# A two-layer decoder step in float32: matmuls on float32 operands as they are, one ring of four weight chunks, sums over eight table blocks, and a gates' table stored by half tile

## The chip, the cores and the metric

The kernel runs on one core of one Trainium2 chip. Times are device microseconds (us) for one launch.

## The reference, cut to what matters

N = 520 tokens (512 of a prompt and 8 of eight decode requests) of width 1024 go through two layers. Layer 0 mixes with a gated convolution and a forgetting attention, layer 1 with a chunked spatial gate. After each comes the same channel mixer over 16384 experts:

```python
q = (xf @ wq).reshape(n, 8, 2, 128)
s = jnp.einsum('nhpd,hpkd->nhpk', q, keys)       # 8 heads x 2 halves x 128 keys
...                                             # top 16 of each half, top 16 of the 256 sums: 128 experts per token
hi = jax.nn.gelu(jnp.einsum('bed,bd->be', jnp.take(u_tab, ei, axis=0), xi))
y  = jnp.einsum('be,bed->bd', gi * hi, jnp.take(v_tab, ei, axis=0))
```

Every sublayer ends in `x <- LayerNorm(alpha * x + sublayer(x))`. All arrays are float32.

## The kernel before

Activations lie transposed: a tile `[128, 8, 520]` holds the model width on 8 x 128 rows and the tokens along the free axis. A matmul streams one half of the tokens, 260 columns.

**Experts as dense tables.** Nothing is gathered. The first table computes gelu(u_e x) for all 16384 experts, one chunk of 128 experts at a time (128 chunks per layer), and stores each `hid` of 128 x 520 to DRAM. A second DRAM array, `gates`, gets for each expert and token the gate or zero. It is built while the first table runs: for 104 tokens at a time (5 tiles) DVE ranks the scores, writes one-hot rows `oh1`, `oh2` for four tokens (a group; 26 per tile, 130 per layer), PE multiplies them (line 1434, four matmuls) and ACT copies the result to `gst` (line 710); 52 tokens (13 groups) fill half a tile's buffer, which SP stores in four pieces of 832 KB (`store_gates`). Then the second table reads `hl` (hidden) and `gc` (gates) back, multiplies them to `wt`, and adds v_e^T wt over the experts into `res`.

**Three passes.** A weight chunk `[128, 8*128]` is loaded to `wraw` (two slots). ACT copies it to `whi` in the type float32r (line 570), and `wlo = wraw - whi` is formed by DVE (line 816), or by POOL while the first table runs (line 547). The activations are split into `xh` and `xl` the same way (lines 603, 588, 828). `chunk` (line 1241) then issues 8 x 3 x 2 = 48 matmuls: whi xh, whi xl, wlo xh, for each of 8 blocks and 2 halves. 344 such chunks run: 24 (input projection, "ab"), 8 ("wo"), 16 ("wq0"), 128 (first table), 16 ("inc"), 8 ("woc"), 16 ("wq1"), 128. The second table works by groups of four blocks (GROUP = 4, 32 groups a layer): eight output blocks per group, 24 matmuls each (line 1499), then DVE adds the sum to `res` (line 1064). `vraw`, `vhi`, `vlo` have four slots, and `wt` is split into `wth` and `wtl`.

**Order.** Each engine's program is written out by hand. PLAN gives how many pairs of chunks run with no gate group, one, or two behind each chunk: (6,0,0), (0,11,1), (0,11,1), (0,9,2), (0,9,2), (0,1,6), and 5 pairs at the end with none (TAIL), during which the last gates are stored and read back. At a change of tile PE transposes the picks (line 1484) and forms the next scores (line 1453, 16 matmuls). SP issues nearly every DMA in one order: chunk loads, `hid` stores, gates' stores. POOL's queue carries the keys, half of the cached pages, some outputs.

**Norms.** The mean is a matmul with a constant matrix in plain float32 (`mean_block`, line 1275, two matmuls per block), the variance likewise (line 1284). Scores, one-hots and transposes are plain float32 matmuls too.

Of the kernel before, what the change touches and what calls it, by code (L numbers as in the profile page):

```python
# [9 lines left out]
F32 = mybir.dt.float32  # L23
F32R = mybir.dt.float32r
U32 = mybir.dt.uint32
I32 = mybir.dt.int32
ALU = mybir.AluOpType
# [3 lines left out]
P = 128  # L31
# [22 lines left out]
GROUP = 4  # L54
NG = 128 // GROUP


PLAN = [(6, 0, 0), (0, 11, 1), (0, 11, 1), (0, 9, 2), (0, 9, 2), (0, 1, 6)]
TAIL = 5
GROUPS = TT // SUB  # L60
EXP_AT = 17
RANK_PARTS = 48
RANK_IN = 22
PIECES = 4
assert (sum(map(sum, PLAN)) + TAIL) * 2 == P and len(PLAN) == NT + 1
assert all(2 * one + 4 * two == GROUPS for _, one, two in PLAN[1:])
# [4 lines left out]
N_AB, N_WO, N_WQ, N_U, N_INC = 24, 8, 16, 128, 16  # L71
C_AB = 0
C_WO0 = C_AB + N_AB
C_WQ = [C_WO0 + N_WO, 0]
C_U = [C_WQ[0] + N_WQ, 0]
C_INC = C_U[0] + N_U
C_WOC = C_INC + N_INC
C_WQ[1] = C_WOC + N_WO
C_U[1] = C_WQ[1] + N_WQ

# [6 lines left out]

# [15 lines left out]

class Steps:
# [24 lines left out]
def trunk(nc, i, o):  # L129
    with ExitStack() as ctx:  # L130
        used = [nc.sbuf_base + (-nc.sbuf_base) % 64]

        def place(name, shape, dtype, at=None):

            n = int(np.prod(shape[1:])) * 4
            if at is None:
                at = used[0]
                used[0] += (n + 31) // 32 * 32
            return nc.alloc_sbuf_tensor_at(name, list(shape), dtype, offset=at)


# [4 lines left out]
        at_xh = used[0]  # L146
        xh = place("xh", [P, KB, N], F32R)
        xl = place("xl", [P, KB, N], F32R)
        res = place("res", [P, KB, N], F32)
        wraw = place("wraw", [P, 2, KB * P], F32)  # L150
        whi = place("whi", [P, 2, KB * P], F32R)
        wlo = place("wlo", [P, 2, KB * P], F32R)
# [7 lines left out]

        kv = place("kv", [P, 2, PAGES * 512], F32, at_xh)
# [17 lines left out]

# [3 lines left out]
        lfc = place("lfc", [P, PAGES, DEC, HEADS], F32)  # L183
        later = place("later", [P, PAGES, DEC, HEADS], F32, at_xt + 0)
        lfn = place("lfn", [HEADS, BH], F32, at_xt + 13312)
        ps = place("ps", [BH, PAGES * PAGE], F32, at_xt + 2048)
        psd = place("psd", [BH, BH], F32, at_xt + 13568)
        sm = place("sm", [BH, 8], F32)
        ptp = place("ptp", [P, PAGES, 96], F32, at_xt + 10240)
        om = place("om", [P, 2, 512], F32, at_xt + 6144)  # L190
        t3 = place("t3", [P, AB, DEC], F32)
        assert used[0] <= nc.sbuf_usable_end, used[0]

        used[0] = phase
        scores = place("scores", [P, NPAIR, P], F32, at_xt)
        keys = place("keys", [P, NPAIR, P], F32, at_xt + 8192)
        eq = place("eq", [P, HJ, TOPK], F32, at_ln)
        q_t = place("q_t", [P, NPAIR, N], F32)
# [13 lines left out]
        choice_end = used[0]  # L212

        used[0] = phase
        vraw = place("vraw", [P, 4, GROUP * P], F32)
        vhi = place("vhi", [P, 4, GROUP * P], F32R)
        vlo = place("vlo", [P, 4, GROUP * P], F32R)
        wth = place("wth", [P, 2, GROUP, N], F32R)
        wtl = place("wtl", [P, 2, GROUP, N], F32R)
        gc = place("gc", [P, GROUP, N], F32)  # L220
        hl = place("hl", [P, GROUP, N], F32)
        wt = place("wt", [P, 2, N], F32)

        hid = place("hid", [P, 2, N], F32, max(used[0], choice_end))
        used[0] = max(used[0], choice_end) + 2 * 4 * N
        assert used[0] <= nc.sbuf_usable_end, used[0]
# [9 lines left out]
        gates = [nc.dram_tensor(f"gates{n}", (P, P, N), F32, kind="Internal").ap() for n in range(DEPTH)]  # L236

        hidden = [nc.dram_tensor(f"hidden{n}", (P, P, N), F32, kind="Internal").ap() for n in range(DEPTH)]

        pstr = ctx.enter_context(nc.psum_tensor("pstr", [P, 2, 2, 512], F32))  # L240
# [4 lines left out]

# [6 lines left out]
        w_in = [sem(f"w_in{n}") for n in range(2)]  # L252
        kv_in = [[sem(f"kv_in{n}{half}") for half in range(2)] for n in range(2)]
        v_in = [sem(f"v_in{n}") for n in range(4)]
        g_in = [sem(f"g_in{n}") for n in range(4)]
        h_out = [sem(f"h_out{n}") for n in range(2)]
        h_in = [sem(f"h_in{n}") for n in range(GROUP)]
# [6 lines left out]
        w_hi = sem("w_hi")  # L264
        w_lo = sem("w_lo")
        u_lo = sem("u_lo")
        chunk_done = sem("chunk_done")
        chunk_taken = sem("chunk_taken")
        x_hi = sem("x_hi")
        x_lo = sem("x_lo")  # L270
# [71 lines left out]
        def lo_ready(e, first, pair, slot):  # L342


            by_pool = P - 2
            if first in C_U and (not isinstance(pair, int) or pair > 0):
                e.wait_ge(u_lo, pair * 2 + (C_U.index(first) * by_pool + slot - 1))
            else:
                e.wait_ge(w_lo, pair * 2 + (first + slot + 1 - (by_pool if first > C_U[0] else 0)))

        def load_cached(e, b, slot, table, used_before):

# [17 lines left out]

        @block.sync
        def _(e):
            for dst, src in ((xt[:], i["xt"]), (wf[:], i["wf"]), (vec[:], i["vec"]), (cst[:], i["cst"])):
                e.dma_start(dst, src).then_inc(setup_in, 16)

            def load_chunk(before, pair, slot, src):

                if before is not None:  # L380
                    lo_ready(e, *before, slot)
                e.dma_start(wraw[:, slot, :], src.rearrange("a p k c -> p (a k c)")).then_inc(w_in[slot], 16)

            def load_stage(first, count, table, row0, before, done=0):
                if not done:
                    for slot in range(2):
                        load_chunk(before, first // 2, slot, table[row0 + slot:row0 + slot + 1])
                if count == 2:
                    return
                with e.Fori(1, count // 2) as p:  # L390
                    for slot in range(2):
                        load_chunk((first, p - 1), p + first // 2, slot, table[bass.ds(p * 2 + (row0 + slot), 1)])

            def load_v(layer, g, v):

                at = g * 8 + (layer * NG * 8 + v)
                if v >= 4 or layer or not isinstance(g, int) or g > 0:
                    e.wait_ge(v_lo, at - 3)
                e.dma_start(vraw[:, v % 4, :], i["v"][bass.ds(at, 1)].rearrange("a p c -> p (a c)")).then_inc(v_in[v % 4], 16)

            def peer_tables(layer):
                subs = GH // SUB
                base = C_U[layer]

                def load_u(pair):
                    before = (C_WQ[layer], N_WQ // 2 - 1) if isinstance(pair, int) and pair == 0 else (base, pair - 1)
                    for slot in range(2):
                        load_chunk(before, pair + base // 2, slot, i["u"][bass.ds(pair * 2 + (layer * P + slot), 1)])

                def store_h(pair):  # L410

                    for slot in range(2):
                        e.wait_ge(chunk_taken, pair * 2 + (base + slot + 1))
                        e.dma_start(hidden[layer][bass.ds(pair * 2 + slot, 1)].rearrange("a p n -> p (a n)"),
                                    hid[:, slot, :]).then_inc(h_out[slot], 16)

                def store_gates(half, part):

                    n = P // PIECES
                    e.wait_ge(gate_taken, (half + 1 + layer * NT * 2) * subs)  # L420
                    e.dma_start(gates[layer][part * n:(part + 1) * n, :, half * GH:(half + 1) * GH].rearrange("a b n -> b a n"),
                                gst[:, half % 2, part * n:(part + 1) * n, :]).then_inc(gates_out[half % 2], 16)

                def load_h(g, j):
                    at = g * GROUP + (layer * P + j)
                    if layer or not isinstance(g, int) or g > 0:
                        e.wait_ge(g_used, at - 3)
                    e.dma_start(hl[:, j, :], hidden[layer][bass.ds(g * GROUP + j, 1)].rearrange("a p n -> p (a n)")).then_inc(h_in[j], 16)
                    e.dma_start(gc[:, j, :], gates[layer][bass.ds(g * GROUP + j, 1)].rearrange("a p n -> p (a n)")).then_inc(g_in[j], 16)

                load_u(0)
                store = {}
                start = 0
                for w, (zero, one, two) in enumerate(PLAN):
                    if w:
# [1212 lines left out]
```

## Time and profile before

| | |
|---|---|
| time, median of 3 runs | 4361.48 us (4360.32 to 4365.89) |
| profiled execution, first to last instruction | 4402.0 us |
| PE busy / DVE / ACT / POOL | 4151.5 / 2675.8 / 1465.7 / 765.7 us |
| bytes moved, mean rate | 633.66 MB, 144 GB/s |
| packets under 512 B | 359736 of 582347 |

The profile gives for its own execution the span alone; the median of the timed runs lies 40.5 us below it. PE counts as busy from the start of a matmul to its modelled end, and matmuls overlap in the pipe, so the busy share is no measure of its rate: start-to-start times are. A plain float32 matmul appears as two records of MATMUL (and two of LDWEIGHTS), a float32r one as one. "xN" counts records.

### The profile page before, as it was taken

To read this page: it belongs to the slowest core of one execution; us is meant where nothing else is said; L and a number is where in the kernel's file an instruction comes from. 1 tells how busy PE (TensorE), PEld (TensorE's weight loads), DVE (VectorE), ACT (ScalarE), POOL (GpSimd) and SP (SyncE) were. 2 spreads that over 40 slices of the span, in tenths; PEclk is the share of its full clock that TensorE was granted. 3 is DMA by queue.
4 is the path that set the end of the run, shared out by engine and by line. 5 is a ranking of instruction groups with operands and counts; after the bars stand their busy time and mean duration, and the time that the engine had idled before them with its cause. 6 is when DMAs were issued, how large, how long until landed. Compare 5 with 4: busy or idle time off the path is not lost.

```text
span 4402.0 us, 85855 instructions
## 1 busy us (share of the span) xinstructions
PE 4151.5 (94%) x32404; PEld 3973.3 (90%) x32404; DVE 2675.8 (61%) x5472; ACT 1465.7 (33%) x2084; POOL 765.7 (17%) x430
## 2 busy tenths in 40 slices
PE   8889999999898899999999999999999989999998
PEld 8635899989898899999999789999999889999998
DVE  2332368787786266666653336868787626666665
ACT  3221333434434322222224233433343432222223
POOL 4111123333232300000001012333333320000000
PEclk9989999999999999999999799999999999999999
DMA  4444235766777955555542023576696786555553
GB/s 120 131 128 139 77 113 133 145 132 139 141 139 137 182 183 184 183 184 184 183 134 74 28 77 113 135 144 135 141 147 146 132 174 193 182 182 183 184 184 112
DMA packets 582347, 633.66 MB, mean 144 GB/s; under 512 B 359736, under 2 KB 359864, under 8 KB 581584
## 3 DMA queue, kind: packets, MB, share of 16 engines
q1 hardware_dynamic: 573760, 608.77, 55.0%
q0 software_dynamic: 8464, 23.38, 1.8%
q8 instruction: 62, 1.02, 0.1%
q14 instruction: 61, 0.50, 0.0%
HBM read 491.36 MB, written 140.66 MB: 144 GB/s over the span
## 4 chain that ended last, share of the span: by engine, by line
PE 49%; issue 39%; POOL 8%; ACT 2%; DVE 2%; DMA 1%; POOLq 0%; SPq 0%; ACTq 0%; DVEq 0%
PE aux L1499 33%; PE pstr L1241 9%; POOL wlo L547 8%; PE pstr L1366 1%; PE pstr L1386 1%; PE aux L1284 1%; PE pstr L1339 1%; PE aux L1546 1%; PE aux L1545 0%; PE aux L1275 0%; DVE rstd L847 0%; PE aux L1319 0%; PE aux L1329 0%; ACT xt L604 0%; PE pstr L1275 0%
## 5 line engine op out<-in xcount | busy, mean ns | idle before, releaser
L1241 PE MATMUL pstr<-xh,whi 128*128 128x260 f32 x5504 | 1155.3, 292 | 114.1 <-POOL wlo L547 86.4
L1241 PE MATMUL pstr<-xh,wlo 128*128 128x260 f32 x5504 | 1124.2, 286 | 0.0
L1241 PE MATMUL pstr<-xl,whi 128*128 128x260 f32 x5504 | 1122.6, 286 | 0.0
L1241 PEld LDWEIGHTS pstr<-xh,whi 128*128 128x128 f32 x5504 | 868.7, 193 | 124.8 <-issue 85.5
L547 POOL TENSOR_TENSOR wlo<-wraw,whi 128x1024 fp32r<-128x1024 f32 x252 | 633.4, 2515 | 1460.6 <-ACT whi L570 1459.1
L1241 PEld LDWEIGHTS pstr<-xl,whi 128*128 128x128 f32 x5504 | 867.6, 193 | 0.0
L1241 PEld LDWEIGHTS pstr<-xh,wlo 128*128 128x128 f32 x5504 | 864.9, 192 | 0.0
L1499 PE MATMUL aux<-wth,vhi 128*128 128x260 f32 x4096 | 827.0, 283 | 7.5 <-DVE res L1064 7.5
L1499 PE MATMUL aux<-wth,vlo 128*128 128x260 f32 x4096 | 826.8, 284 | 0.0
L1499 PE MATMUL aux<-wtl,vhi 128*128 128x260 f32 x4096 | 825.5, 283 | 0.0
L1499 PEld LDWEIGHTS aux<-wth,vhi 128*128 128x128 f32 x4096 | 633.4, 189 | 8.5 <-DVE vlo L1043 7.9
L1199 DVE TENSOR_SCALAR oh<-cst,pickt 128x128 f32<-128x128 f32 x1040 | 637.7, 674 | 0.0
L1499 PEld LDWEIGHTS aux<-wth,vlo 128*128 128x128 f32 x4096 | 632.8, 189 | 0.0
L1499 PEld LDWEIGHTS aux<-wtl,vhi 128*128 128x128 f32 x4096 | 631.2, 189 | 0.0
L1043 DVE TENSOR_TENSOR vlo<-vraw,vhi 128x512 fp32r<-128x512 f32 x512 | 352.1, 688 | 308.9 <-ACT vhi L757 308.9
L764 ACT ACTIVATE wth<-wt 128x520 fp32r<-128x520 f32 x256 | 163.2, 638 | 1025.0 <-DVE wt L1052 1025.0
L696 ACT ACTIVATE hid<-pstr 128x520 f32<-128x520 f32 x256 | 156.5, 611 | 1038.5 <-PE pstr L1241 794.0
L1064 DVE TENSOR_TENSOR res<-res,aux 128x520 f32<-128x520 f32 x512 | 354.6, 693 | 209.1 <-PE aux L1499 209.1
L1196 DVE TENSOR_TENSOR oh<-cst,pickt 128x512 f32<-128x512 f32 x260 | 201.2, 774 | 395.5 <-PE aux L1434 318.3
L570 ACT ACTIVATE whi<-wraw 128x1024 fp32r<-128x1024 f32 x344 | 361.5, 1051 | 122.4 <-PE pstr L1241 86.7
L1434 PE MATMUL aux<-oh,oh 128*128 128x128 f32 x2080 | 282.1, 284 | 41.1 <-ACT gst L710 27.7
L710 ACT ACTIVATE gst<-aux 128x512 f32<-128x512 f32 x260 | 312.7, 1240 | 15.1 <-PE aux L1434 14.9
(194 smaller groups left out, 2906.5 us busy)
## 6 DMA issues: line engine op xcount, KB each, us to landing
wraw<-in_u SPq DMA_DIRECT2D x256, 512.0 KB, 3.8
vraw<-in_v SPq DMA_DIRECT2D x512, 256.0 KB, 2.9
hidden<-hid SPq DMA_DIRECT2D x256, 260.0 KB, 2.2
gates<-gst SPq DMA_DIRECT2D x80, 832.0 KB, 18.5
hl<-hidden SPq DMA_DIRECT2D x256, 260.0 KB, 2.7
gc<-gates SPq DMA_DIRECT2D x256, 260.0 KB, 3.9
wraw<-in_w SPq DMA_DIRECT2D x88, 512.0 KB, 3.5
kv<-in_ck SPq DMA_DIRECT2D x32, 256.0 KB, 3.1
```

Of the source, the lines that this page charges most:

```text
L547: e.tensor_tensor(wlo[:, slot, :], wraw[:, slot, :], whi[:, slot, :].bitcast(F32), ALU.subtract).then_inc(u_lo, 1)
L570: e.activation(whi[:, slot, :], wraw[:, slot, :], ACT.Copy).then_inc(w_hi, 1)
L696: e.activation(halves(hid[:, slot, :]), pstr[:, slot, :, 0:HALF], ACT.Gelu_apprx_tanh).then_inc(chunk_taken, 1)
L710: e.activation(gst[:, half % 2, :, n % subs * SUB:(n % subs + 1) * SUB].rearrange("p a n -> p n a"), aux[:, n % 2, :].rearrange("p (n a) - ...
L764: e.activation(wth[:, par, j, :], wt[:, j % 2, :], ACT.Copy).then_inc(wt_hi, 1)
L1043: e.tensor_tensor(vlo[:, v % 4, :], vraw[:, v % 4, :], vhi[:, v % 4, :].bitcast(F32), ALU.subtract).then_inc(v_lo, 1)
L1064: e.tensor_tensor(r, r, aux[:, 2 * (v % 2):2 * (v % 2) + 2, 0:HALF], ALU.add).then_inc(v_taken, 1)
L1196: e.tensor_tensor(oh2[:, slot], spread(c(IOTA), 1, shape), spread(pickt[:, 1, at:at + SUB], 2, shape), ALU.is_equal).then_inc(oh_ready, 1)
L1199: e.tensor_scalar(oh1[:, slot, r, :], c(IOTA), pickt[:, 0, at + r:at + r + 1], pickt[:, 2, at + r:at + r + 1], ALU.is_equal, ALU.mult).the ...
L1241: mm = e.matmul(pstr[:, slot, h, 0:HALF], w[:, slot, k * P:(k + 1) * P], x[:, k, h * HALF:(h + 1) * HALF], start=k == 0 and w is whi and x ...
L1434: mm = e.matmul(aux[:, slot, r * P:(r + 1) * P], oh2[:, slot, r, :], oh1[:, slot, r, :], start=True, stop=True)
L1499: mm = e.matmul(aux[:, 2 * (v % 2) + h, 0:HALF], w[:, v % 4, j * P:(j + 1) * P], x[:, par, j, h * HALF:(h + 1) * HALF], start=j == 0 and w ...
```

## The change

All rounding and subtracting goes: `xh`, `xl`, `whi`, `wlo`, `vhi`, `vlo`, `wth`, `wtl` and the instructions that fill them. Weights of both kinds pass through one ring of four 512 KB slots that PE reads directly; SP refills a slot once PE is done with it. Both tables use the same `chunk` and the same PSUM tile `acc`.

```diff
-                    for w, x in ((whi, xh), (whi, xl), (wlo, xh)):
-                        for h in range(2):
-                            mm = e.matmul(pstr[:, slot, h, 0:HALF], w[:, slot, k * P:(k + 1) * P],
-                                          x[:, k, h * HALF:(h + 1) * HALF],
-                                          start=k == 0 and w is whi and x is xh, stop=k == KB - 1 and w is wlo)
+                    for h in range(2):
+                        mm = e.matmul(acc[:, slot % 2, h, 0:HALF], ring[:, slot, k * P:(k + 1) * P],
+                                      operand[:, k, h * HALF:(h + 1) * HALF], start=k == 0, stop=k == KB - 1)
```

The second table sums eight blocks per output block: GROUP = 8, 16 groups a layer, 128 chunks of 16 matmuls where there were 256 steps of 24; DVE adds to `res` 128 times instead of 256.

```diff
+            def load(n, slot, src, fresh=False):
+                if not fresh:
+                    e.wait_ge(chunk_done, n - (RING - 1))
+                e.dma_start(ring[:, slot, :], src.rearrange("a p k c -> p (a k c)")).then_inc(w_in[slot], 16)
...
-PLAN = [(6, 0, 0), (0, 11, 1), (0, 11, 1), (0, 9, 2), (0, 9, 2), (0, 1, 6)]
-TAIL = 5
+WINDOWS = [[0] * 20] + [[1] * 20 + [1, 1, 2, 2]] * 4 + [[3] * 8 + [2, 0, 0, 0]]
```

WINDOWS counts gate groups behind each single chunk: 20 chunks without, four tiles of 24 chunks, then three groups behind each of 8 chunks, two behind the next, and three chunks with none. `hid` gets four slots instead of two.

The gates' array is ordered by half tile, so that a partition's row of a store is 32 x 52 floats (6656 B) in one run, where it was runs of 52 floats (208 B). POOL's queue reads it back, one load of 8 blocks into `gc0` or `gc1` in runs of 8 x 52 floats (1664 B); DVE multiplies in place into `hl`, four pieces per group.

```diff
-        gates = [nc.dram_tensor(f"gates{n}", (P, P, N), F32, kind="Internal").ap() for n in range(DEPTH)]
+        gates = [nc.dram_tensor(f"gates{n}", (2 * NT, P, P, GH), F32, kind="Internal").ap() for n in range(DEPTH)]
...
+                for m in range(N_U):
+                    if m + RING < N_U:
+                        load_u(m + RING)
+                    else:
+                        load_v(m + RING - N_U, m % RING)
+                    store_h(m)
+                    for half, end in enumerate(HALF_ENDS):
+                        if half < 2 * NT - 1 and end < m <= end + PIECES:
+                            store_gates(half, m - end - 1)
+                        elif half == 2 * NT - 1 and m == end + 1:
+                            for part in range(PIECES):
+                                store_gates(half, part)
...
+                for par in range(2):
+                    e.wait_ge(gates_out[par], 16 * PIECES * NT * (layer + 1))
+
+                def load_gates(g, par):
+                    if layer or not isinstance(g, int) or g >= 2:
+                        e.wait_ge(wt_ready, g * 4 + (layer * NG * 4 - 4))
+                    e.dma_start(gc[par][:], gates[layer][:, :, bass.ds(g * GROUP, GROUP), :].rearrange("h p a n -> p h a n")
+                                ).then_inc(g_in[par], 16)
```

At the start SP loads `xt`, then four weight chunks, and only then `wf`, `vec` and `cst`, for which PE's first matmul waits; POOL's queue loads one request's cached keys there too (2 MB). After a norm PE waits for each block of `xt` itself (`ln_out`) instead of for its low part.

## Rows read from the trace of the kernel before

**Rows 1.** The page: busy time by engine, then the chain by engine and line.

```profile
PE 4151.5 (94%) x32404; PEld 3973.3 (90%) x32404; DVE 2675.8 (61%) x5472; ACT 1465.7 (33%) x2084; POOL 765.7 (17%) x430
...
PE 49%; issue 39%; POOL 8%; ACT 2%; DVE 2%; DMA 1%; POOLq 0%; SPq 0%; ACTq 0%; DVEq 0%
```

**Rows 2.** Stretches by stage: start:end, length, busy (records) by engine, PE clock, DMA, GB/s.

```profile
0.00:21.91 21.91, 9.37 (x33) 3.28 (x33) 8.93 (x12) 7.50 (x11) 7.55 (x17) 1.00 0.59 168
21.91:160.40 138.49, 138.49 (x1153) 138.44 (x1152) 33.17 (x30) 38.90 (x50) 41.98 (x64) 1.00 0.34 100
...
401.98:454.01 52.03, 52.03 (x406) 51.44 (x406) 16.64 (x20) 9.63 (x11) 0.00 (x0) 0.97 0.24 71
454.01:473.57 19.56, 10.61 (x46) 7.62 (x45) 13.02 (x16) 10.58 (x15) 0.75 (x1) 0.94 0.09 28
473.57:570.77 97.20, 95.73 (x768) 94.36 (x768) 28.18 (x27) 32.30 (x43) 13.26 (x9) 0.98 0.30 91
...
575.29:1546.76 971.47, 901.48 (x7330) 896.71 (x7329) 694.62 (x1700) 370.99 (x428) 318.65 (x126) 0.96 0.70 141
1546.76:2294.68 747.92, 744.18 (x6166) 743.41 (x6165) 482.88 (x757) 214.63 (x381) 0.00 (x0) 1.00 0.56 179
...
2314.49:2416.00 101.51, 99.52 (x789) 97.61 (x789) 28.17 (x27) 42.56 (x51) 12.67 (x8) 0.98 0.24 75
...
2664.90:3628.62 963.72, 897.64 (x7331) 893.01 (x7329) 685.06 (x1700) 370.64 (x428) 314.79 (x126) 0.96 0.71 142
```

**Rows 3.** The same view, inside the first table of layer 0.

```profile
586.89:638.79 51.90, 51.90 (x435) 51.90 (x433) 45.81 (x137) 16.86 (x21) 23.05 (x9) 1.00 0.45 139
655.99:715.57 59.58, 59.58 (x507) 59.58 (x506) 53.50 (x163) 24.10 (x28) 22.21 (x9) 1.00 0.35 111
1417.38:1462.46 45.08, 45.08 (x387) 45.08 (x386) 30.61 (x62) 20.91 (x23) 14.74 (x6) 1.00 0.95 143
638.79:649.36 10.57, 9.76 (x85) 9.53 (x84) 2.71 (x2) 5.10 (x8) 4.74 (x2) 1.00 0.40 141
812.95:825.69 12.74, 11.58 (x102) 11.35 (x101) 6.54 (x15) 7.91 (x11) 4.84 (x2) 1.00 0.38 107
```

**Rows 4.** PE in order of time at a block of the mean: start, us, instruction, records.

```profile
420.88 1.04 PE L1275 MATMUL aux<-res,cst 128*128 128x260 f32 x4
```

**Rows 5.** Line 1275 alone: duration min/median/max in ns, then first and last start.

```profile
L1275 PE MATMUL pstr<-res,cst x64: 381/382/383, 2275.9 to 4379.1; 128*128 128x260 f32 x64
```

**Rows 6.** Who waited for whom, the whole span: us in total, times, longest.

```profile
ACT hid L696 <- DMA hidden<-hid: 244.3, 26, 14.1
...
PE pstr L1241 <- POOL wlo L547: 86.4, 22, 6.4
```

**Rows 7.** DVE in order of time with POOL's subtraction beside it, then without.

```profile
1439.92 3.21 DVE L1199 TENSOR_SCALAR oh<-cst,pickt 128x128 f32<-128x128 f32 x4
1443.05 0.68 DVE L1196 TENSOR_TENSOR oh<-cst,pickt 128x512 f32<-128x512 f32 x1
1443.65 1.10 DVE L1199 TENSOR_SCALAR oh<-cst,pickt 128x128 f32<-128x128 f32 x4
```

**Rows 8.** Groups of instructions: busy, mean ns, idle before them.

```profile
L710 ACT ACTIVATE gst<-aux 128x512 f32<-128x512 f32 x260 | 312.7, 1240 | 15.1 <-PE aux L1434 14.9
```

**Rows 9.** DMA issues: tile, queue, count, KB each, median us from issue to landing.

```profile
wraw<-in_u SPq DMA_DIRECT2D x256, 512.0 KB, 3.8
...
gates<-gst SPq DMA_DIRECT2D x80, 832.0 KB, 18.5
...
gc<-gates SPq DMA_DIRECT2D x256, 260.0 KB, 3.9
...
xt<-in_xt SPq DMA_DIRECT2D x1, 2080.0 KB, 7.6
...
keys<-in_keys POOLq DMA_DIRECT2D x2, 1024.0 KB, 6.9
...
lfc<-in_clf POOLq DMA_DIRECT2D x64, 4.0 KB, 2.0
```

More of the change, by code:

```diff
@@ L53 @@
 SUB = 4
-GROUP = 4
-NG = 128 // GROUP
-PLAN = [(6, 0, 0), (0, 11, 1), (0, 11, 1), (0, 9, 2), (0, 9, 2), (0, 1, 6)]
-TAIL = 5
 GROUPS = TT // SUB
-EXP_AT = 17
+HALF_GROUPS = GH // SUB
+GROUP = 8
+NG = P // GROUP
+RING = 4
+HID = 4
+PIECES = 4
 RANK_PARTS = 48
[L63 to L66, printed above, removed]
+RANK_IN = 24
+EXP_AT = 22
 NEG = -3.0e38
 SCALE = HD ** -0.5
[L71 to L79, printed above, removed]
+N_AB, N_WO, N_WQ, N_U, N_V, N_INC = 24, 8, 16, 128, 128, 16
+STAGES = ("ab", "wo", "wq0", "u0", "v0", "inc", "woc", "wq1", "u1", "v1")
+SIZES = dict(zip(STAGES, (N_AB, N_WO, N_WQ, N_U, N_V, N_INC, N_WO, N_WQ, N_U, N_V)))
+FIRST = {s: sum(SIZES[x] for x in STAGES[:n]) for n, s in enumerate(STAGES)}
+BY_DVE = ("wo", "v0", "woc", "v1")
+TAKEN_BEFORE = {s: sum(SIZES[x] for x in STAGES[:n] if (x in BY_DVE) == (s in BY_DVE)) for n, s in enumerate(STAGES)}
+WINDOWS = [[0] * 20] + [[1] * 20 + [1, 1, 2, 2]] * 4 + [[3] * 8 + [2, 0, 0, 0]]
+STARTS = [sum(map(len, WINDOWS[:w])) for w in range(NT + 1)]
+assert len(WINDOWS) == NT + 1 and sum(map(len, WINDOWS)) == N_U and all(sum(w) == GROUPS for w in WINDOWS[1:])
+EXP_FIRST = 16
 SMP = {"operands": 0, "bias": 1, "keys": 2, "max": 17, "exp": 19, "norm": 19, "turn": 20, "turned": 20, "values": 21}
@@ L101, with half_ends @@
 N_VEC = 112
+def half_ends():
+    ends, groups = [], 0
+    for w, window in enumerate(WINDOWS):
+        for c, count in enumerate(window):
+            groups += count
+            while groups >= (len(ends) + 1) * HALF_GROUPS and len(ends) < 2 * NT:
+                ends.append(STARTS[w] + c)
+    return ends
+HALF_ENDS = half_ends()
 class Steps:
@@ L340, in ca, with wait_taken @@
             return cab[0:rows, at:at + P]
[L342 to L349, printed above, removed]
+        def wait_taken(e, stage, index):
+            e.wait_ge(dve_taken if stage in BY_DVE else act_taken, index + (TAKEN_BEFORE[stage] + 1))
         def load_cached(e, b, slot, table, used_before):
@@ L394, in load_v @@
[L394 to L399, printed above, removed]
-            def peer_tables(layer):
[L402 to L415, printed above, removed]
+            e.dma_start(xt[:], i["xt"]).then_inc(setup_in, 16)
@@ new lines, in load, with load_stage @@
+            def load(n, slot, src, fresh=False):
+                if not fresh:
+                    e.wait_ge(chunk_done, n - (RING - 1))
+                e.dma_start(ring[:, slot, :], src.rearrange("a p k c -> p (a k c)")).then_inc(w_in[slot], 16)
+            def load_stage(stage, table, row0, start=0):
+                with e.Fori(start // RING, SIZES[stage] // RING) as q:
+                    for slot in range(RING):
+                        load(q * RING + (FIRST[stage] + slot), slot, table[bass.ds(q * RING + (row0 + slot), 1)])
@@ new lines, in _ @@
+            for slot in range(RING):
+                load(slot, slot, i["w"][slot:slot + 1], fresh=True)
+            for dst, src in ((wf[:], i["wf"]), (vec[:], i["vec"]), (cst[:], i["cst"])):
+                e.dma_start(dst, src).then_inc(setup_in, 16)
+            load_stage("ab", i["w"], 0, RING)
+            for slot in range(RING):
+                load(FIRST["wo"] + slot, slot, i["w"][N_AB + slot:N_AB + slot + 1])
+            e.wait_ge(pages_in, 16)
+            load_cached(e, 0, 0, i["ck"], None)
@@ new lines, in _, with load_u, load_v, store_h @@
+            load_cache(e, 0)
+            load_stage("wo", i["w"], 24, RING)
+            load_stage("wq0", i["w"], 32)
+            def peer_tables(layer):
+                u, v = FIRST[f"u{layer}"], FIRST[f"v{layer}"]
+                def load_u(m):
+                    load(u + m, m % RING, i["u"][layer * P + m:layer * P + m + 1])
+                def load_v(at, slot):
+                    load(v + at, slot, i["v"][bass.ds(at + layer * NG * KB, 1)])
+                def store_h(m):
+                    wait_taken(e, f"u{layer}", m)
+                    e.dma_start(hidden[layer][m // GROUP, :, m % GROUP, :], hid[:, m % HID, :]).then_inc(h_out[m % HID], 16)
@@ L431, in peer_tables @@
[L431 to L435, printed above, removed]
-                        done = next(r for r in range(one + two) if 2 * (r + 1) + 2 * max(0, r + 1 - one) >= subs)
-                        for part in range(PIECES):
-                            store.setdefault(start + done + 1 + part // 2, []).append((2 * w - 2, part))
-                            store.setdefault(start + one + two + part // 2, []).append((2 * w - 1, part))
-                    start += zero + one + two
@@ L463, in peer_tables @@
-                for slot in range(2):
-                    e.wait_ge(h_out[slot], 16 * (P // 2) * (layer + 1))
-                def period(g, more):
-                    for v in range(8):
-                        if not (isinstance(g, int) and g == 0 and v < 4):
-                            load_v(layer, g, v)
-                        if more and v % 2 == 0:
-                            load_h(g + 1, v // 2)
-                period(0, True)
-                with e.Fori(1, NG - 1) as g:
-                    period(g, True)
@@ new lines, in peer_tables, with period @@
+                for slot in range(HID):
+                    e.wait_ge(h_out[slot], 16 * (N_U // HID) * (layer + 1))
+                def period(g, par, more=True, last=False):
+                    for at in range(KB):
+                        if not (last and at >= KB - RING):
+                            load_v(g * KB + (at + RING), at % RING)
+                        if more and at < 4:
+                            if at == 0:
+                                e.wait_ge(chunk_done, g * KB + (v + 1))
+                            load_h(g + 1, at, 1 - par)
@@ L490, in _ @@
+            load_stage("woc", i["w"], 64)
+            load_stage("wq1", i["w"], 72)
             peer_tables(1)
@@ L715, in gate_exponentials @@
                     e.activation(bv[0:TT, :, :], bv[0:TT, :, :], ACT.Exp).then_inc(gate_exp, 1)
-                pair = 0
-                for w, (zero, one, two) in enumerate(PLAN):
+                for w, window in enumerate(WINDOWS):
                     tt = w + layer * NT
@@ L1082, in peer @@
[L1082 to L1092 removed]
+                v = FIRST[f"v{layer}"]
@@ new lines, in take_v, with period @@
+                def take_v(g, at):
+                    e.wait_ge(chunk_done, g * KB + (v + at + 1))
+                    if not (isinstance(g, int) and g == 0):
+                        e.wait_ge(dve_taken, g * KB + (TAKEN_BEFORE[f"v{layer}"] + at - 7))
+                    r = halves(res[:, at, :])
+                    e.tensor_tensor(r, r, acc[:, at % 2, :, 0:HALF], ALU.add).then_inc(dve_taken, 1)
+                def period(g, par, more=True):
+                    for at in range(KB):
+                        if more and at >= 4:
+                            gated(g + 1, at - 4, 1 - par)
+                        take_v(g, at)
@@ L1436, in gate_group @@
                     mm.then_inc(gate_done, 1)
-                def first_table(pair):
-                    for slot in range(2):
-                        chunk(C_U[layer], pair, slot)
-                pair = 0
-                for w, (zero, one, two) in enumerate(PLAN):
+                for w, window in enumerate(WINDOWS):
                     tt = w + layer * NT
```

622 lines of the change are left out of this document (203 added, 419 removed).

## The prediction, made before the changed kernel was run

> **What bounds the kernel now.** I read the page's busy times and chain first [rows 1]: PE is busy 94% of the span and PE with "issue" (time in which PE waited for nothing that is shown) makes 88% of the chain; no other engine is above 61%. So PE's stream is the bound nearly everywhere, and the question is what one chunk costs on PE. I then cut the span into stages [rows 2]. The reader is to see that the input projection takes 138.49 us for 24 chunks, 5.77 us each, with PE never idle, and the second table 747.92 us at clock 1.00: neither waits for anyone. The first table differs: inside it nine bare chunks take 51.90 us (5.77 each), nine with one gate group 59.58 (6.62 each), six with two groups 45.08 (7.51 each) [rows 3], so a group costs 0.85 to 0.89, say 0.87. A change of tile costs 10.57 - 5.77 = 4.8 the first time and 12.74 - 7.51 = 5.2 later [rows 3]. Built from these the stage would be 128 x 5.77 + 130 x 0.87 + (4.8 + 3 x 5.2 + 1, the last change forming no scores) = 738.6 + 113.1 + 21.4 = 873 us, and it took 971.47 and 963.72 [rows 2]. About 98 and 91 us a layer are stalls: PE waits for POOL's `wlo` (86.4 us in both layers), which hangs behind ACT, which waits for `hid` to be stored (244.3 us) [rows 6]; and the clock there is 0.96 [rows 2].
>
> **The price of a chunk.** 48 rounded matmuls become 16 native ones. The kernel before has native matmuls of the very shape, 128x260, in the mean: four records (two matmuls) take 1.04 us in all and one lasts 0.382 [rows 4, 5], so they start (1.04 - 0.382)/3 = 0.219 us apart, and the 64 records stand for 32 matmuls (2 layers x 8 blocks x 2 halves). One native matmul is 0.438 us; three rounded ones are 3 x 5.77/48 = 0.361. A chunk becomes 32 x 0.219 = 7.02 us, up 1.25 (22%). Fresh weights for every record do not add to that: the one-hot matmuls change weights at each of 8 records and need only 0.87/8 = 0.109 us [rows 3], half of 0.219. Bounds: below, 260 columns at 2.4 GHz (clock 1.00) give 0.108 a stream, two streams 0.217; above, two records at the rounded spacing, 2 x 0.120 = 0.240. I take 0.219, the row of the same shape.
>
> The Trainium skill ("FP8 and Floating Point Precision", TensorE Precision Notes) says that true FP32 takes four passes through the array. The trace agrees in the count: 0.438 us is four times 0.109. If a pass cost as much as a rounded one does here (0.120), a chunk would be 7.69 us and the time would come to about 5380 us by that reading; the row of the mean is nearer, and decides.
>
> **Part by part, against the profiled execution (4402.0 us).**
> - Start. `cst` lands behind four chunks (2 MB) more on SP's queue, and 2 MB of cached keys come on POOL's. `xt`, as large, landed after 7.6 us, 5.6 net of the 2 that even one of 4 KB needs [rows 9]. Bounds 0 (hidden under the first matmuls) and 15; I take +8.
> - Input projection: 24 x 7.02 - 138.5 = +30. "wo", "woc": 8 chunks each, +10 each. "wq0", "wq1": 16 x 7.02 = 112.3 against 97.2, +15 each; their 4.9 us above 16 x 5.77 (PE behind the two ACT copies per block) goes, since now one copy of 0.8 stands against 0.88 of matmul per block. "inc": 112.3 + 5.2 for six blocks of the mean - 101.5 = +16. Sum +96.
> - Three norm-to-chunk handovers: PE waits for the first `xt` block and no longer for its low part, -1.5 each, -4.5. Attention and the spatial gate are left as they are: their own chains of small steps set them; cost or gain within 5.
> - First table: 128 x 7.02 + 113.1 + 21.4 = 1033.1. The last window puts three groups behind a chunk over two PSUM and one-hot slots. The third's one-hots start when the first is multiplied (0.87) and take 0.68 + 1.10 - overlap, 1.7 us [rows 7], and 0.1 to be noticed, so it starts at 2.7 and not 1.74: 8 x 0.95 = 7.6. Total 1040.7, that is +69 and +77. The stalls go because nothing stands between ring and PE, a slot is refilled three chunks (21 us) ahead against 3.8 for a load [rows 9], and `hid` has four slots. DVE was held by POOL's subtraction (3.21 us for four one-hots against 1.10 without [rows 7]); without it a group costs it 1.7 us of 7.9. ACT pays 1.24 per group [rows 8]. Neither is near PE. If some stalls stay, up to 20 a layer.
> - Handover to the second table. TAIL hid it under ten chunks, and PE went on without a gap. Now the last group sits behind chunk 124 and its half tile is stored only after chunk 125, for SP first waits to refill the ring and to store `hid`. From the end of chunk 125: about 1.5 until issued, four stores of 832 KB, POOL's wake-up 1, a load of 2080 KB, a first product of 1.4, against two chunks (14.0) left. No row has stores of 6656 B runs: bounds are the 832 KB at the rate of `xt` (2.2 each, 11 in all with the latency) and the present 18.5 each (74). For the load: 7.6 as `xt`, or 8 x 1.9 + 2 = 17 as `gc` in 2080 B runs [rows 9]. I take 13.6 (a chunk's rate: 512 KB in 3.8 - 2) and 13.8 (twice `keys`, the row on POOL's queue). Stall 1.5 + 13.6 + 1 + 13.8 + 1.4 - 14.0 = 17, with 1 for a lowered clock 18 a layer, +36. Ends: 9 and about 92.
>
> The Trainium skill ("DMA: Bandwidth & Descriptors", Anatomy of one DMA) fits a DMA by 2.0 us plus its bytes over 436 GB/s; by that fit `xt` needs 6.9, the trace has 7.6, and the handover would stall PE some 6 us instead of 17, the sum 22 us lower.
>
> - Second table: 128 x 7.02 = 898.6 plus what the stage has now beyond its matmuls, 747.9 - 738.6 = 9.3: 907.9, +160 each, +320. The DVE adds and products, 8 x 0.7 + 4 x 1.4 in 56 us, hide under chunks; the next group's load is asked for a whole group ahead. If that cover were gone, see rival B.
>
> Sum: 8 + 96 - 4.5 + 69 + 77 + 36 + 320 = +601, a profiled span near 5003. The timed runs of before lie 40.5 below its profile. If that is a constant share, the time is 4957; if it lies in the stalls of the first table, which now go, it is near 5003. I take 4975.
>
> **The rivals.**
> A. *Not slower.* The native record streams its operand fewer times when weights change than where the mean uses one constant. For it: the span's difference is all one number, and the mean is the only native matmul of 260 columns in a tight row. Against: the one-hot records, fresh weights each, take 0.109 for 128 columns, which is again two streams. It decides from a record of 0.219 - 601/(600 x 32) = 0.188 us down. With three streams in two records (0.179 each, 5.74 a chunk) the time is 4975 - 600 x 1.28 = 4207.
> B. *The second table waits for its gates.* A group has 56 us. If a load with 1664 B runs on POOL's queue went at the rate of the 208 B stores (832 KB in 18.5), it would take 46, beside 8 chunk loads of 1.6 and the hidden's 6: 65 us, and 30 or so groups lose 9 each: 5245. For it: the queue carried only small loads before. Against: `gc` with 2080 B runs lands 260 KB in 3.9.
> C. *The handover is at its long end* (stores keep 18.5 each): +75 a layer, 5125.
> D. *More comes back than I count* (attention starts with its pages loaded, the handover at its short end, fewer stalls in timed runs): down to 4900.
>
> **Chances.** Forecast 82%, D below 4925 6%, A 3% (of it 1% near no change), B 4%, C 5%. The range for 8 in 10 is 4925 to 5040: below, handover 9, no cost at the start and the proportional 40; above, no 40 and 20 us more of stall. B and C lie outside. A measurement here tells 0.2% (9 us) from no change; slower by more than that 97%, within 1%, faster 2%.
>
> **What would show it.** In the changed profile: line `acc<-ring` with 32 records a chunk 0.219 apart and stages of 168, 62, 112 us; the first table near 1041 with no wait of PE in the first windows; a wait of PE for `hl` or DVE of about 17 us before the second table; that table near 908 at clock 1.00; POOL nearly idle. It is wrong if a chunk is not near 7.0 us, or if PE idles inside either table.

## The result and the profile after

The changed kernel takes 5001.32 us (median of 4 runs, 5000.82 to 5004.6) where the one before takes 4363.68 (median of 4): 1.1465 times as long (95% interval 1.1448 to 1.1482). Forecast were 4975 us, 4925 to 5040. The profiled span is 4999.2 us.

The same view by stage as [rows 2], of the changed kernel. In order: start, "ab", attention, "wo", "wq0", first table, the gap between the tables, second table (all of layer 0), "inc", and the two tables of layer 1.

```profile
0.00:33.54 33.54, 9.54 (x33) 3.34 (x33) 2.04 (x2) 1.28 (x1) 12.84 (x26) 1.00 0.63 204
33.54:201.96 168.42, 168.42 (x769) 145.83 (x768) 4.15 (x6) 17.08 (x27) 40.81 (x62) 1.00 0.28 79
201.96:444.37 242.41, 209.30 (x664) 83.90 (x663) 85.71 (x281) 50.79 (x145) 34.46 (x61) 0.87 0.56 142
444.37:506.63 62.26, 62.26 (x278) 53.68 (x278) 5.06 (x8) 0.00 (x0) 0.00 (x0) 0.97 0.19 60
524.67:639.94 115.27, 115.27 (x512) 99.22 (x512) 4.53 (x6) 14.23 (x22) 12.75 (x9) 0.97 0.25 78
644.54:1686.13 1041.59, 1032.41 (x5281) 910.43 (x5279) 480.38 (x1690) 260.99 (x295) 0.00 (x0) 1.00 0.44 132
1686.13:1699.16 13.03, 0.17 (x2) 0.04 (x1) 1.39 (x2) 0.60 (x1) 1.93 (x2) 0.70 0.97 334
1699.16:2604.15 904.99, 904.99 (x4116) 784.09 (x4117) 160.74 (x190) 0.00 (x0) 13.31 (x14) 1.00 0.43 143
2622.47:2741.13 118.66, 118.66 (x533) 102.54 (x534) 5.67 (x7) 24.49 (x30) 12.94 (x8) 0.98 0.22 67
...
3014.99:4056.58 1041.59, 1032.41 (x5281) 910.43 (x5279) 480.34 (x1690) 261.03 (x295) 0.00 (x0) 1.00 0.43 131
4069.61:4973.81 904.20, 904.20 (x4116) 783.55 (x4117) 160.75 (x190) 0.00 (x0) 13.30 (x14) 1.00 0.43 142
```

"ab" has 768 records where it had 1152 and takes 168.42 us where it took 138.49: 7.02 us a chunk, 0.219 a record. Two thirds as many records need 22% more time. The second table is PE without a gap at clock 1.00, and takes 157 us more. The page's busy line says the same of the span: PE is busy 97% instead of 94%, and what was taken from DVE, ACT and POOL was work that ran beside it.

```profile
PE 4848.5 (97%) x22804; PEld 4113.0 (82%) x22804; DVE 1468.9 (29%) x4180; ACT 703.7 (14%) x924; POOL 159.1 (3%) x210
```

Inside the first table, answering to [rows 3]: 18 chunks without gate groups, 22 with one each, 8 with three each.

```profile
651.56:777.79 126.23, 126.23 (x577) 109.44 (x576) 46.25 (x170) 13.75 (x21) 0.00 (x0) 1.00 0.41 113
788.75:962.70 173.95, 173.95 (x883) 153.42 (x882) 84.26 (x313) 39.85 (x44) 0.00 (x0) 1.00 0.40 116
1569.26:1656.29 87.03, 79.69 (x450) 70.70 (x449) 40.92 (x124) 33.50 (x34) 0.00 (x0) 1.00 0.43 138
```

That is 7.01, 7.91 and 10.88 us a chunk: a group costs 0.89, and three of them 3.87 instead of 2.68, PE idle for about 1 us of it. DMA issues of the same page, answering to [rows 9]:

```profile
gates<-gst SPq DMA_DIRECT2D x80, 832.0 KB, 5.9
...
gc<-gates POOLq DMA_DIRECT2D x32, 2080.0 KB, 9.2
```

Differences of the two profiles by stage, against the terms of the prediction:

| | forecast | measured |
|---|---|---|
| start | +8 | +11.6 |
| "ab" | +30 | +29.9 |
| "wo", "woc" | +20 | +21.5 |
| "wq0", "wq1", "inc" | +46 | +51.7 |
| three norms | -4.5 | -4.5 |
| first tables | +69, +77 | +70.1, +77.9 |
| gaps between the tables | +36 | +26.1 |
| second tables | +320 | +313.2 |
| attention, spatial gate | within 5 | +0.8, -1.3 |
| span | +601 | +597.2 |

### The profile page after: what moved, and what is told of

It reads as the page before. It is cut to its first block, busy times and chain, and to the rows that moved or that the text cites. A ratio compares the mean times of both kernels' runs of the same rounds, so it can differ in the third digit from the quotient of the medians.

```text
span 4999.2 us, 57331 instructions
## 1 busy us (share of the span) xinstructions
PE 4848.5 (97%) x22804; PEld 4113.0 (82%) x22804; DVE 1468.9 (29%) x4180; ACT 703.7 (14%) x924; POOL 159.1 (3%) x210
## 4 chain that ended last, share of the span: by engine, by line
PE 95%; DVE 1%; ACT 1%; DMA 1%; issue 1%; SPq 0%; POOLq 0%; POOL 0%; ACTq 0%; DVEq 0%
PE acc L1004 84%; PE aux L1196 4%; PE acc L1122 1%; PE acc L1140 1%; PE aux L1037 1%; PE aux L1209 1%; PE aux L1044 1%; PE acc L1098 0%; PE aux L1272 0%; PE aux L1271 0%; DMA gc<-gates 0%; DMA cst<-in_cst 0%; DVE rstd L658 0%; PE aux L1079 0%; DVE oh L964 0%
## 5 line engine op out<-in xcount | busy, mean ns | idle before, releaser
L1004 PE MATMUL acc<-xt,ring 128*128 128x260 f32 x10496 | 2344.1, 383 | 17.9 <-ACT xt L519 17.9
L1004 PEld LDWEIGHTS acc<-xt,ring 128*128 128x128 f32 x10496 | 1982.0, 191 | 314.7 <-issue 19.4
L1004 PE MATMUL acc<-hl,ring 128*128 128x260 f32 x8192 | 1802.4, 383 | 25.7 <-DVE hl L838 25.7
L1004 PEld LDWEIGHTS acc<-hl,ring 128*128 128x128 f32 x8192 | 1559.7, 190 | 266.8 <-issue 26.5
L846 DVE TENSOR_TENSOR res<-res,acc 128x520 f32<-128x520 f32 x256 | 178.2, 696 | 1488.1 <-PE acc L1004 1488.1
L591 ACT ACTIVATE hid<-acc 128x520 f32<-128x520 f32 x256 | 154.8, 605 | 1480.8 <-PE acc L1004 1480.8
L1196 PEld LDWEIGHTS aux<-oh,oh 128*128 128x128 f32 x2080 | 266.4, 192 | 30.0 <-DVE oh L964 17.7
L964 DVE TENSOR_SCALAR oh<-cst,pickt 128x128 f32<-128x128 f32 x1040 | 288.6, 341 | 0.0
L838 DVE TENSOR_TENSOR hl<-hl,gc 128x1040 f32<-128x1040 f32 x128 | 157.4, 1234 | 78.5 <-DMA gc<-gates 78.5
L1122 PE MATMUL acc<-kv,qd 128*64 128x512 f32 x128 | 62.5, 634 | 0.0
```

What stands on the lines that cost most here:

```text
L591: e.activation(halves(hid[:, slot, :]), acc[:, slot % 2, :, 0:HALF], ACT.Gelu_apprx_tanh).then_inc(act_taken, 1)
L838: e.tensor_tensor(w, w, gc[par][:, :, 2 * piece:2 * piece + 2, :].rearrange("p h j n -> p j h n"), ALU.mult).then_inc(wt_ready, 1)
L846: e.tensor_tensor(r, r, acc[:, at % 2, :, 0:HALF], ALU.add).then_inc(dve_taken, 1)
L964: e.tensor_scalar(oh1[:, slot, r, :], c(IOTA), pickt[:, 0, at + r:at + r + 1], pickt[:, 2, at + r:at + r + 1], ALU.is_equal, ALU.mult).the ...
L1004: mm = e.matmul(acc[:, slot % 2, h, 0:HALF], ring[:, slot, k * P:(k + 1) * P], operand[:, k, h * HALF:(h + 1) * HALF], start=k == 0, stop= ...
L1122: mm = e.matmul(cached[0:BH, half, :].rearrange("p (g c) -> p g c", g=4), qd[:, b, k, :], pages[:, :, k * P:(k + 1) * P], start=False, sto ...
```

## The experiments

A stage table agrees easily with a sum built from it. The runs ask whether the native records alone make the step, and what the rest of the change does. The kernel before was run again beside each of the three groups of runs, each on another chip: it took 4424, 4436 and 4429 us there, so ratios and not differences to 4364 are compared. On which chip the first comparison ran is not known. Where two variants of different groups are subtracted below, this scatter of 0.3% (12 us) of the kernel before is to be kept in mind.

**Native records on the kernel before, everything else kept.**

```diff
-                    for w, x in ((whi, xh), (whi, xl), (wlo, xh)):
-                        for h in range(2):
-                            mm = e.matmul(pstr[:, slot, h, 0:HALF], w[:, slot, k * P:(k + 1) * P],
-                                          x[:, k, h * HALF:(h + 1) * HALF],
+                    for h in range(2):
+                        mm = e.matmul(pstr[:, slot, h, 0:HALF], whi[:, slot, k * P:(k + 1) * P].bitcast(F32),
+                                      xh[:, k, h * HALF:(h + 1) * HALF].bitcast(F32), start=k == 0, stop=k == KB - 1)
...
```

> The kernel before with one part of the change alone: each three rounded matmuls become one native float32 matmul on the high parts (whi and xh, vhi and wth); every rounding, subtraction, load, store and wait stays, and the low parts' share of the sums is left out. Theory: 600 chunks times 1.25 = +750 from the native records, less the first table's stalls, which a chunk longer by 1.25 us (128 a layer) lets the 208 B stores hide in part: 5000 to 5130 where before is 4436. Rival (the native record costs more or less than 0.219 with fresh weights in this order): a chunk away from 7.0 us in the profile, 4700 or 5300.

Measured: 5033.42 us, 1.1362 times before (1.133 to 1.1394). "ab", first and second table of layer 0:

```profile
21.85:190.27 168.42, 168.42 (x769) 145.84 (x768) 33.60 (x30) 38.83 (x50) 42.51 (x64) 1.00 0.27 82
634.39:1705.35 1070.96, 1041.59 (x5281) 916.92 (x5280) 682.16 (x1700) 371.76 (x427) 308.57 (x126) 0.99 0.64 128
1705.35:2611.92 906.57, 904.02 (x4117) 783.13 (x4116) 493.89 (x757) 214.06 (x381) 0.00 (x0) 1.00 0.47 147
```

"ab" is the changed kernel's to the hundredth, though ACT rounds and DVE subtracts beside it. The matmuls alone bring the whole slowdown; the removal of all rounding, the ring and the new layout together only take it from 5033 to 5004, on other chips. The step is 604 us here and not 750, since part of the longer chunks fills old stalls: the first table keeps 36 us above the 1034.7 that the same matmuls take in a kernel without stalls (below), where the kernel before had 98.

**The gates' array by half tile, alone.**

```diff
-        gc = place("gc", [P, GROUP, N], F32)
+        gc = [place(f"gc{n}", [P, 2 * NT, GROUP, GH], F32) for n in range(2)]
...
-                    e.dma_start(gates[layer][part * n:(part + 1) * n, :, half * GH:(half + 1) * GH].rearrange("a b n -> b a n"),
+                    e.dma_start(gates[layer][half, :, part * n:(part + 1) * n, :],
```

> The kernel before with one part of the change alone: the gates' array ordered by half tile (6656 B runs in the store; read back per group of four blocks in runs of 832 B). Theory (the 208 B stores hold up SP's queue, so hid and the next chunk come late, ACT and POOL after them): the stalls of the first table, 98 and 91 us in the profile, mostly go, 4363 becomes 4190 to 4250. Rival (the stalls come from POOL's subtraction and DVE holding each other up): 4330 to 4365.

Beside the order of the array this edit changes how it is read back, by groups of four blocks into two buffers. Measured: 4264.42 us, 0.9638 (0.9616 to 0.966). The 4190 to 4250 were meant for a kernel before of 4363, that is 0.960 to 0.974 of it, so the theory holds, with a remainder. Tables of layer 0:

```profile
574.46:1473.69 899.23, 877.28 (x7330) 874.46 (x7329) 694.90 (x1700) 371.99 (x428) 320.01 (x126) 0.99 0.46 154
1473.69:2221.03 747.34, 744.09 (x6165) 743.31 (x6164) 483.22 (x757) 214.88 (x381) 0.00 (x0) 1.00 0.56 177
```

899 where [rows 2] have 971 and the sum without stalls 873. The second table takes 747 as before, so the new reading back gives nothing, and the gain is the store's. The waits and SP's issues of the stores (ns, min/median/max) show the way it works, before and then here:

```profile
ACT hid L696 <- DMA hidden<-hid: 244.3, 26, 14.1
L421 SPq DMA_DIRECT2D gates<-gst x80: 427/3400/11885, 746.0 to 3575.8; - x80
...
ACT hid L708 <- DMA hidden<-hid: 14.3, 2, 7.5
L421 SPq DMA_DIRECT2D gates<-gst x80: 426/432/2686, 745.1 to 3449.8; - x80
```

With 208 B runs SP is held for 3.4 us by a store in the median and for up to 11.9, and cannot issue what comes behind; with long runs it is held for 0.43. PE's wait for POOL's `wlo` falls from 86.4 us to 10.3. POOL's subtraction is still there, so it was not what made most of the stalls.

**A third slot for `hid` on top.**

```diff
-        hid = place("hid", [P, 2, N], F32, max(used[0], choice_end))
+        hid = place("hid", [P, 3, N], F32, max(used[0], choice_end))
```

> As the half-tile gates alone, and hid with three slots instead of two. Theory: what the shorter stores leave of the waits for hid goes, 0 to 30 us below that kernel. Rival (hid was only held by the long stores): no difference to it within 5 us.

Measured: 4262.51 us, 0.9634 (0.9613 to 0.9655), the same as without. The rival holds: with short stores two slots were enough.

**Even windows on top of that.**

```diff
-PLAN = [(6, 0, 0), (0, 11, 1), (0, 11, 1), (0, 9, 2), (0, 9, 2), (0, 1, 6)]
-TAIL = 5
+PLAN = [(6, 0, 0), (0, 11, 1), (0, 11, 1), (0, 11, 1), (0, 11, 1), (0, 1, 6)]
+TAIL = 3
...
-                    if pair == P // 2 - 3:
+                    if pair == P // 2 - 2:
```

> The kernel before with half-tile gates, three hid slots, and the five tiles' windows evened out: (0,11,1) four times, then (0,1,6) and three pairs at the end instead of five. Theory (what is left of the stalls, 26 us a layer, sits where two groups follow a chunk while DVE ranks): 15 to 30 us below the kernel with half-tile gates and three hid slots, that is 0.961 to 0.965 times... of the kernel before less 0.4 to 0.7%. Rival (the shorter end no longer hides the last half tile): no gain, or up to 20 us slower than that kernel.

Measured: 4221.38 us, 0.952 (0.9501 to 0.954), 41 us less than with the old windows, in another group of runs: more than forecast.

```profile
575.75:1452.30 876.55, 867.60 (x7330) 865.93 (x7329) 698.85 (x1700) 371.44 (x428) 320.06 (x126) 1.00 0.47 157
1452.30:2199.52 747.22, 744.00 (x6166) 743.22 (x6164) 482.95 (x757) 214.87 (x381) 0.00 (x0) 1.00 0.56 178
```

876.55 against the 873 worked out from single chunks: the first table has next to no stalls left, and the 23 us to 899, twice, are about the step in time. PE's wait for the one-hots, 23.9 us with the old windows, is gone. This kernel beats both others, with three rounded passes.

**Native records on that kernel.**

> The same edit on the kernel with half-tile gates, three hid slots and even windows (4221 us), which has no stalls to hide: theory 4221 + 750 = 4971, 4960 to 4985, so that the matmuls alone make the step. Rival (the gain of 4221 over 4436 is lost when PE is slower, or part of the +750 hides): under 4940.

Measured: 4965.10 us, 1.1214 times before (1.1186 to 1.1242), against 0.952 without the edit.

```profile
22.85:191.28 168.43, 168.43 (x769) 146.20 (x768) 32.77 (x29) 38.80 (x50) 41.54 (x63) 1.00 0.27 82
636.88:1671.59 1034.71, 1030.42 (x5281) 911.84 (x5280) 693.24 (x1700) 370.81 (x427) 312.79 (x126) 1.00 0.38 133
1671.59:2576.54 904.95, 902.33 (x4117) 783.66 (x4116) 494.10 (x757) 214.06 (x381) 0.00 (x0) 1.00 0.47 146
```

+743.7 us in time, for 600 x 1.25 = 750 expected, with the two kernels in different groups of runs. It is the price of the native records without stalls around them. The kernel is also 39 us faster than the changed one (5004, on another chip), which has less to do on every other engine: in layer 0 that one has a gap of 13.0 us which this one lacks, a first table 6.9 longer and a start 10.7 longer, and the second tables are equal.

**Three rounded matmuls in the changed kernel.**

```diff
-                    for h in range(2):
-                        mm = e.matmul(acc[:, slot % 2, h, 0:HALF], ring[:, slot, k * P:(k + 1) * P],
-                                      operand[:, k, h * HALF:(h + 1) * HALF], start=k == 0, stop=k == KB - 1)
+                    for n_pass in range(PASSES):
+                        for h in range(2):
+                            mm = e.matmul(acc[:, slot % 2, h, 0:HALF], wr[:],
+                                          xr[:, 0, h * HALF:(h + 1) * HALF],
...
```

> The changed kernel with each native matmul replaced by three float32r matmuls of the same size on one fixed rounded block (the chunk loads, waits and everything else stay; the sums are no longer the model's). Theory (the slowdown is the price of native records, 0.438 us a matmul against 3 x 0.120): a chunk of 48 records takes 5.77 us instead of 7.02, 600 chunks give 5001 - 750 = 4251 us, 4235 to 4275, with the stall before the second table 2 or 3 us longer. Rival (the ring, the waits on it or the new order cost PE time): less than two thirds of that comes back, 4500 us or more.

Measured: 4220.71 us (4210.01 to 4239.57), 0.9547 (0.951 to 0.9584): 30 us below the forecast of 4251 and outside its range (4235 to 4275), so the size was off; but all of the 750 comes back and the rival (4500 or more) falls. "ab" is as forecast; the two second tables, of equal work, differ by 18 us:

```profile
31.64:170.01 138.37, 138.37 (x1153) 138.29 (x1152) 4.15 (x6) 17.12 (x27) 41.30 (x63) 1.00 0.31 96
...
1473.36:2216.57 743.21, 743.21 (x6165) 742.63 (x6166) 160.88 (x190) 0.00 (x0) 13.29 (x14) 1.00 0.50 175
```

```profile
3470.82:4195.68 724.86, 724.86 (x6165) 724.28 (x6166) 160.81 (x190) 0.00 (x0) 13.30 (x14) 1.00 0.51 177
```

724.86 is a spacing of 0.118 us for a rounded record against 0.121; PE has no idle time in either. Why the same fixed block runs at two spacings stays open, and the 750 is better taken from the kernels above.

**The old order of the gates' array in the changed kernel.**

```diff
-        gates = [nc.dram_tensor(f"gates{n}", (2 * NT, P, P, GH), F32, kind="Internal").ap() for n in range(DEPTH)]
+        gates = [nc.dram_tensor(f"gates{n}", (P, P, N), F32, kind="Internal").ap() for n in range(DEPTH)]
...
```

> The changed kernel with the gates' array ordered as before (stores in 208 B runs, read back in 2080 B runs). Theory: with no rounding between ring and PE, four ring slots and four of hid cover stores of 18.5 us; only the stores of the last half tile are in the open, 4 x (18.5 - 2.9) = +62 us a layer, less what overlaps, so 5050 to 5130. Rival (the ring cannot cover them): stalls of 50 us or more a layer inside the first table as before, 5150 or more.

Measured: 5061.18 us, 1.1447 (1.1421 to 1.1473), 57 to 60 above the changed kernel: within the range, at its low end. First table, gap, then the stores on the page and SP's issues of them:

```profile
644.78:1686.39 1041.61, 1032.43 (x5281) 910.44 (x5279) 480.59 (x1690) 260.79 (x295) 0.00 (x0) 1.00 0.65 128
1686.39:1729.48 43.09, 0.17 (x2) 0.03 (x1) 1.39 (x2) 0.60 (x1) 1.79 (x2) 0.56 1.07 186
```

```profile
gates<-gst SPq DMA_DIRECT2D x80, 832.0 KB, 13.5
...
L377 SPq DMA_DIRECT2D gates<-gst x80: 424/432/15244, 900.0 to 4097.4; - x80
```

The first table does not feel the 208 B runs (1041.61 and 1041.59). Only the gap does, 43.1 instead of 13.0, where four stores are issued one behind the other; elsewhere this kernel issues one behind each chunk and the kernel before two together, and SP is held for 0.43 us in the median and not for 3.4. So the same stores that cost the kernel before 160 us cost this one nothing but their exposed end. Which of its differences covers them is not separated: the four slots of the ring, the four of `hid`, the missing rounding, the longer chunks, or the stores spread out.

**The changed kernel again.**

> The changed kernel unchanged, beside its variants on one chip. Theory: nothing in it depends on short runs, so it takes 4995 to 5010 on any chip, also where the kernel before took 4424. Rival (whole chips differ in speed): its time moves by the same 1.4% as that of before, to about 5070.

Measured: 5004.33 us (4999.47 to 5009.05), where before took 4436.49: 1.1292 (1.1264 to 1.1319). From the first comparison to this one the kernel before moves by 1.7%, this one by 0.1%. That the stalls behind the 208 B stores are what moves fits, but the two kernels differ in much else, and the kernel before with long runs alone was not part of the first comparison; so it is not shown.

**Setup loads ahead of the chunks.**

```diff
+            for dst, src in ((wf[:], i["wf"]), (vec[:], i["vec"]), (cst[:], i["cst"])):
+                e.dma_start(dst, src).then_inc(setup_in, 16)
             for slot in range(RING):
                 load(slot, slot, i["w"][slot:slot + 1], fresh=True)
-            for dst, src in ((wf[:], i["wf"]), (vec[:], i["vec"]), (cst[:], i["cst"])):
-                e.dma_start(dst, src).then_inc(setup_in, 16)
```

> The changed kernel with wf, vec and cst issued ahead of the four first weight chunks, as before; POOL's early page loads stay. Theory (cst waits behind 2 MB on SP's queue): the start returns from 33.5 to 22 us and the whole takes 9 to 12 us less. Rival (the pages on POOL's queue share the engines and delay cst as much): less than 4 us.

Measured: 4994.54 us (4991.41 to 4996.41), 9.8 less than the changed kernel on the same chip, as forecast. Start and attention of this kernel:

```profile
0.00:22.33 22.33, 8.96 (x33) 3.18 (x33) 2.04 (x2) 1.28 (x1) 8.25 (x18) 1.00 0.93 300
...
190.75:441.61 250.86, 214.43 (x664) 84.48 (x663) 85.70 (x281) 50.75 (x145) 34.38 (x61) 0.85 0.56 137
```

The start is 11.2 us shorter; SP's order made it. In the profiled run attention took 250.9 instead of 242.4 with a mean clock of 0.85 instead of 0.87, so a comparison of single profiles can hide such a gain.

**One rounded matmul instead.**

> The changed kernel with each native matmul replaced by one float32r matmul on a fixed rounded block (sums are not the model's): a chunk of 16 records takes 1.92 us of PE, so PE no longer bounds. It shows the next limits of this order: if the loads do (512 KB in 1.8 us beside hid and gates), the second table takes 128 x 3.2 to 3.6 us; DVE or ACT bound the first table at the gate groups, about 3.5 us a group with the ranking. Theory: 2300 to 2700 us. Rival (PE stays the bound through the fixed cost of its records): 5001 - 600 x 5.1 = 1940 us.

Measured, a single run: 2494.11 us, within the theory. "ab", first and second table of layer 0:

```profile
32.91:80.36 47.45, 45.35 (x385) 44.97 (x384) 4.14 (x6) 16.90 (x28) 19.57 (x37) 1.00 0.79 248
431.96:950.99 519.03, 423.11 (x3234) 403.32 (x3232) 474.82 (x1690) 263.28 (x297) 0.00 (x0) 0.93 0.72 252
981.24:1344.07 362.83, 289.69 (x2070) 275.86 (x2071) 161.92 (x191) 0.00 (x0) 13.30 (x14) 0.91 0.95 355
```

Next limits: DVE in the first table (474.8 of 519.0 us busy), and DMA in the second (share 0.95, 2.83 us a chunk, a little under the 3.2 forecast). Against 1041.6 and 905.0 in the changed kernel: PE there needs twice and more what the next limit does.

## Why the prediction was right

- *PE's stream is the bound, so one chunk's cost decides.* Shown by the runs with native matmuls alone: the matmuls alone move 4221 to 4965, and 4429 to 5033.
- *0.219 us a native record, taken from the mean block.* Shown: 0.219 with fresh weights for each record. Rival A (fewer streams) falls. The Trainium skill ("FP8 and Floating Point Precision", TensorE Precision Notes) counts four passes for true FP32, and 0.438 us is four times 0.109; but three rounded matmuls cost 3 x 0.120, so the step is 22% and not the 33% that a count of passes suggests.
- *Stalls of 98 and 91 us from waits for `hid`, and they go.* That they were there and go is shown. The prediction gives no reason for the waits for `hid`; the 208 B stores in SP's queue are about three quarters of the stalls (899 against 971), the crowded windows nearly all the rest (877).
- *The third group costs 0.95 us.* It costs 1.18; sized a little low. The change gives 9.5 us a layer away here.
- *"wq0", "wq1", "inc" +46.* They are +51.7. The prediction put the 4.9 us of "wq0" above 16 x 5.77 down to PE waiting behind ACT's copies and let them go whole. PE's idle time there is 1.5 us of it (97.20 against 95.73 busy); another part is the granted clock, which is 0.50, the lower of its two levels, in the first 4 us behind the norm. This stays in the changed kernel, where PE waits 6.0 us for the norm, is then granted 0.50 again, and "wq0", without a gap in PE, takes 115.3 us and not 112.3. The first 4 us of "wq0", before and after; the 9 records of the second line would be 18 at 0.219:

```profile
473.57:477.57 4.00, 4.00 (x15) 3.52 (x16) 4.00 (x5) 4.00 (x7) 4.00 (x3) 0.50 0.00 0
...
524.67:528.67 4.00, 4.00 (x9) 3.13 (x10) 4.00 (x6) 3.88 (x6) 3.97 (x3) 0.50 0.00 0
```

- *The handover stalls 17 to 18 us.* It stalls 13.0. From the issue of the last stores (1673.33) to POOL's load 13.9 us pass, as reckoned for stores and wake-up (14.6); the load took 10.5 where 13.8 were reckoned from `keys`; `xt` (7.6) would have been about as near. Rival C falls with the 13.9, rival B with the load: 2080 KB in 1664 B runs land in 9.2, far below the 56 us of a group. Two figures of the prediction need a word. Its long end, "about 92", does not come out of its own terms: 1.5 + 74 + 1 + 17 + 1.4 - 14 is 81, so C's price was 60 to 65 us a layer and not 75. And the Trainium skill ("DMA: Bandwidth & Descriptors", Anatomy of one DMA), from which it has the 6 us, gives its fit for DMAs issued through POOL alone, while the stores are SP's; 13.0 is twice as much.
- *Second tables +320.* They are +313.2. The 9.3 us that the stage had beyond its matmuls were carried over whole; 6.4 and 5.6 are left.
- *Start +8.* It is +11.6, and SP's order is the cause.
- *Between two readings of the 40 us that lie between profile and timed runs.* This is most of the 26 us between forecast and time: the profile was forecast at 5003 and is 4999, and time and profile agree now (5001). The reading that put the 40 us into the first table's stalls fits this, but it is not shown: the kernel before took 4424 to 4436 on the later chips, more than its profile of 4402.

Part of the closeness is luck. In the sum of 601 against 597.2, the start and "wq0" to "inc" came out 9 us too low and the gaps and the second tables 17 us too high.

## What to carry to other kernels

Before trading instruction count for heavier instructions on the bounding engine, take both start-to-start times from rows of the same shape: here two thirds as many records took 22% longer, and the kernel that kept all work of DVE, ACT and POOL beside them was no slower than the one that dropped it (4965 and 5004). A change that bundles a loss with gains should be taken apart: its gates' layout, put on the old kernel with an even schedule, makes 0.952 of the time where the bundle makes 1.13. Stalls are cheapest found by building the stage from its undisturbed pieces and comparing (873 built, 971 measured, 877 reached).

## What the runs showed of the hardware that was not expected

- A rounded 128x260 matmul starts every 0.120 us and a native one every 0.438, 3.65 times as long; and in one kernel rounded records of one fixed block ran at 0.118 for a whole table.
- A store of 832 KB lands in 5.9 us (median) with runs of 6656 B and in 13.5 with runs of 208 B in otherwise the same kernel. The Trainium skill ("DMA: Bandwidth & Descriptors", Specifications) asks for at least 512 B a transfer for line rate; the trace agrees in direction, 2.3 times. In the kernel before such a store also held SP, which issued it, for 3.4 us in the median, against 0.43 with long runs.
- POOL's subtraction held four DVE one-hots to 3.21 us instead of 1.10 [rows 7], and yet cost PE almost nothing: with it in place the first table still came to 877 us with even windows. The Trainium skill ("SBUF — State Buffer", SBUF: two separate sides) describes the port pair that the two engines share as an exclusive lock; the trace agrees: the longest one-hot lasts 2.55 us instead of 0.34, and POOL's instruction beside these four 2.48.
